# Row factors of three norms applied at eviction, their sums and rows inside the first four units, and context squares taken two a unit

**Trace summary.** How to read it: one execution, slowest core, us unless ns; L and a number is a source line. 1 busy time by engine, 2 the same in 40 slices (tenths; PEclk the granted TensorE clock), 3 DMA queues, 4 the chain that set the end, 5 groups by cost and what they waited for, 6 DMA issues and landing times.

```text
span 3151.4 us, 41933 instructions
## 1 busy us (share of the span) xinstructions
PE 2870.8 (91%) x15576; PEld 2323.1 (74%) x15576; DVE 1604.7 (51%) x2055; ACT 1086.8 (34%) x1593; POOL 1266.5 (40%) x689
## 2 busy tenths in 40 slices
PE   6999877989998998988878999999988989799997
PEld 6975634778777887766667888888876767687786
DVE  6864674353334254388854422313246976552424
ACT  4534222323223232235433522313242453253332
POOL 3442200424434181486632322222337773434443
PEclk9989898989999999999989999999989999899999
DMA  5226587323223233422121112111222211222221
GB/s 174 91 80 214 169 251 222 100 74 95 93 79 107 81 121 120 147 76 72 61 67 60 67 60 64 63 61 60 74 81 97 71 61 62 93 80 94 93 92 69
DMA packets 116017, 306.80 MB, mean 97 GB/s; under 512 B 36128, under 2 KB 44448, under 8 KB 115232
## 3 DMA queue, kind: packets, MB, share of 16 engines
q1 hardware_dynamic: 87008, 286.06, 27.8%
q10 hardware_dynamic: 28864, 18.76, 2.2%
HBM read 294.95 MB, written 7.45 MB: 96 GB/s over the span
## 4 chain that ended last, share of the span: by engine, by line
PE 72%; DVE 13%; DVEq 5%; ACT 3%; DMA 2%; issue 2%; ACTq 1%; SPq 1%; POOL 0%; POOLq 0%
PE ps L284 35%; PE ps L314 18%; PE ps L305 6%; DVE co L2043 4%; PE ps L1751 2%; DVEq L2044 2%; PE ps L2154 2%; PE ps L664 1%; DMA wraw<-w_ada 1%; DVE sm L2019 1%; DVE pex L2028 1%; DMA wraw<-stream 1%; DVE mv L2233 1%; PE ps L1755 1%; PE ps L1756 1%
## 5 line engine op out<-in xcount | busy, mean ns | idle before, releaser
L245 POOL TENSOR_TENSOR wlo<-wraw,whi 128x1024 fp32r<-128x1024 f32 x373 | 925.6, 2490 | 1707.5 <-ACT whi L237 1706.0
L237 ACT ACTIVATE whi<-wraw 128x1024 fp32r<-128x1024 f32 x373 | 392.6, 1055 | 554.4 <-PE ps L314 174.5
L284 PE MATMUL ps<-xhi,whi 128*128 128x512 f32 (+1 forms) x1328 | 469.8, 370 | 1.7 <-issue 1.7
L284 PE MATMUL ps<-xlo,whi 128*128 128x512 f32 (+1 forms) x1328 | 470.6, 371 | 0.0
L284 PE MATMUL ps<-xhi,wlo 128*128 128x512 f32 (+1 forms) x1328 | 334.0, 371 | 0.0
L284 PEld LDWEIGHTS ps<-xhi,whi 128*128 128x128 f32 x1328 | 240.5, 188 | 48.1 <-issue 2.7
L284 PEld LDWEIGHTS ps<-xlo,whi 128*128 128x128 f32 x1328 | 240.5, 188 | 44.5
L284 PEld LDWEIGHTS ps<-xhi,wlo 128*128 128x128 f32 x1328 | 232.3, 188 | 44.8
L2043 DVE SCALAR_TENSOR_TENSOR co<-ub,vec,co 128x512 f32<-128x512 f32 (+1 forms) x216 | 251.7, 1205 | 5.4 <-issue 0.4
L1024 DVE SCALAR_TENSOR_TENSOR res<-ps,mod,res 128x512 f32 (+1 forms) x64 | 47.6, 748 | 260.0 <-PE ps L305 151.4
L2140 POOL TENSOR_TENSOR co<-co,ct 128x512 f32<-128x512 f32 (+1 forms) x144 | 164.0, 1139 | 20.7 <-issue 0.4
(11 more groups left out here) (390 smaller groups left out, 5723.7 us busy)
## 6 DMA issues: line engine op xcount, KB each, us to landing
wraw<-stream SPq DMA_DIRECT2D x425, 512.0 KB, 3.4
wraw<-w_ada SPq DMA_DIRECT2D x96, 512.0 KB, 4.9
biasb<-attn_bias ACTq DMA_DIRECT2D x32, 256.0 KB, 3.2
xin<-x0T SPq DMA_DIRECT2D x4, 528.0 KB, 6.9
s_u<-uk ACTq DMA_DIRECT2D x8, 264.0 KB, 3.4
res<-x0T ACTq DMA_DIRECT2D x1, 2048.0 KB, 8.6
s_y<-yk ACTq DMA_DIRECT2D x64, 32.0 KB, 4.4
yf<-s_y SPq DMA_DIRECT2D x8, 256.0 KB, 2.9
```

Source lines behind the costliest of these rows:

```text
L237: act.activation(whi[:, s], wraw[:, s], ACT.Copy).then_inc(hi_done[s], 1)
L245: pool.tensor_tensor(wlo[:, s], wraw[:, s], whi[:, s].bitcast(F32), ALU.subtract).then_inc(lo_done[s], 1)
L284: last = pe.matmul(ps[:, bank, 0:b - a], w[:, s, kt], x[:, kt, c0 + a:c0 + b], start=start, stop=stop)
```

**Timings so far.**

| | before |
|---|---|
| profiled execution, its time | 3153.16 us |
| its span | 3151.4 us, mean granted clock 0.958 |
| PE busy | 2870.8 us (91%) |
| DVE, ACT, POOL busy | 1604.7, 1086.8, 1266.5 us |
| chain that ended last, by engine | PE 72%, DVE 13%, DVE's queue 5%, ACT 3% |
| DVE addition of a product (L1022) | x48, mean 687 ns |
| weight split, high part on ACT (L237) | x373, mean 1055 ns |
| weight split, low part on POOL (L245) | x373, mean 2490 ns |

**Reference program.**

```python
def _rmsnorm(x, g):
    y = x * lax.rsqrt(jnp.mean(x * x, axis=-1, keepdims=True) + 1e-5)
    return y * g

y = y * jax.nn.silu(z)                      # end of _ssd_mixer
y_ssd = _rmsnorm(y, g_ssd)                  # norm "ssd"
...
v = y @ w_glu + b_glu                       # end of _s5_mixer
y_s5 = _rmsnorm(v[..., :1024] * jax.nn.sigmoid(v[..., 1024:]), g_s5)   # norm "s5"
...
h = h + jnp.concatenate([y_ssd, y_s5], -1) @ w_out
m = _rmsnorm(h, g_mlp) @ w_up               # norm "mlp"
h = h + jnp.square(jax.nn.relu(m)) @ w_down
```

**Patch.** The norm's row factor is the same for all features of a token, so it commutes with the product. For the norms "ssd", "s5" and "mlp" the high and low parts are now made of the tile times its gain alone. The sums over partitions are issued inside the quad after its third tile (`early`), the rows before its tail (`between`), and the row multiplies the product when VectorE takes it out of PSUM: by one more operation in `add_unit_dve`, and in the MLP by max(x, 0) * row, which takes the place of ScalarE's Relu; the square moves from VectorE to ScalarE. In "s5" the parts are made tile by tile within the GLU. In "ssd" the sums of the first two chunks leave their place ahead of the last chunk's products. The first of the MLP's four rounds is unrolled out of the loop. In the last round the squares of the context are taken two a unit in the first four units, in place of one a unit in eight. The loads of the next four units go ahead of those for the S5 part.

```diff
 def pe_quad(...):
         for kt in range(tail):
+            if early and kt == 3:
+                early()
...
+        if between:
+            between()
         for j in range(R):
             product(j, wlo, xh, tail - 1)
...
+    def raw_hi_act(act, n, kt, src, g, dst):
+        act.activation(dst[:, kt, 0:SEQ], src(kt), ACT.Copy, scale=g(kt)).then_inc(n_hi.sem, 1)
+    def raw_row_dve(dve, n):
+        r = norm_row_dve(dve, n, SEQ)
+        dve.tensor_copy(nrs[:, 0:SEQ], r)
+        dve.drain()
+        return nrs[:, 0:SEQ]
+    def raw_lo_dve(dve, n, kt, src, g, hi, lo):
+        dve.wait_ge(n_hi.sem, n_hi.past("hi", hi_before[n] + kt))
+        dve.scalar_tensor_tensor(lo[:, kt, 0:SEQ], src(kt), g(kt), hi[:, kt, 0:SEQ].bitcast(F32), ALU.mult, ALU.subtract).then_inc(n_lo.sem, 1)
...
 def ssd_pe(pe):
-        pe.wait_ge(d_wm.sem, d_wm.past("wm", 2 * (NCH - 2)))
-        for c in (1, 2):
-            ssd_sums_pe(pe, c)
         for g in range(2):
             ssd_y_pe(pe, NCH - 1, g)
         ada_turn(pe, 2)
-        for c in (NCH - 2, NCH - 1):
-            ssd_sums_pe(pe, c)
...
 def add_unit_dve(..., r=None):
         dve.wait_ge(unit_done[s], rnd + 2)
+        if r is not None:
+            dve.tensor_tensor(ps[:, s, 0:T], ps[:, s, 0:T], r, ALU.mult)
+            dve.drain()
...
+    def out2_act(act):
+        for m in range(NT):
+            split_hi(act, U_OUT2 + m + R)
+            if m:
+                norm_square(act, n, m - 1, rsrc, SEQ, added)
+        s, rnd = slot(U_OUT2 + NT - 1)
+        act.wait_ge(unit_done[s], rnd + 2)
+        for kt in range(NT):
+            added(act, kt)
+            raw_hi_act(act, n, kt, rsrc, g1("g_mlp"), xhi)
+        norm_square(act, n, NT - 1, rsrc, SEQ, added)
+        norm_root_act(act, n, SEQ, "eps5")
+    def out2_dve(dve):
+        r = raw_row_dve(dve, NORM["s5"])
+        for m in range(NT):
+            add_unit_dve(dve, U_OUT2 + m, 0, 0, m, res, SEQ, r=r)
+            if m:
+                norm_add(dve, n, m - 1, SEQ)
+        dve.drain()
+        for kt in range(NT):
+            raw_lo_dve(dve, n, kt, rsrc, g1("g_mlp"), xhi, xlo)
+        norm_add(dve, n, NT - 1, SEQ)
+        norm_rec_dve(dve, n, SEQ)
+    def raw_pe(pe, U, n, xh, xl, sums):
+        pe_quad(pe, U, 0, 0, xh, xl, SEQ, early=sums, between=lambda: norm_rows_pe(pe, NORM[n], SEQ), **normed(n))
+        for j in range(R):
+            pe_unit(pe, U + R + j, 0, 0, xh, xl, SEQ)
...
 def mlp_act: (one round)
-                act.activation(rl[:, m % 2], ps[:, s, :], ACT.Relu).then_inc(acc_free[s], 1)
+                act.activation(rv[:, m % 2], rl[:, m % 2], ACT.Square).then_inc(m_v.sem, 1)
                 split_hi(act, U_FF + m + R, c, 4)
                 act.activation(hhi[:, m], rv[:, m % 2], ACT.Copy).then_inc(m_h.sem, 1)
-                if c is LAST:
-                    norm_square(act, first, m, context.src, CTX, lambda e, kt: e.wait_ge(s_c, 16))
+                for kt in (2 * m, 2 * m + 1) if c is LAST and m < 4 else ():
+                    norm_square(act, first, kt, context.src, CTX, lambda e, kt: e.wait_ge(s_c, 16))
 def mlp_dve: (one round)
-                dve.tensor_tensor(rv[:, m % 2], rl[:, m % 2], rl[:, m % 2], ALU.mult).then_inc(m_v.sem, 1)
+                dve.scalar_tensor_tensor(rl[:, m % 2], ps[:, s, :], 0.0, r, ALU.max, ALU.mult).then_inc(acc_free[s], 1)
...
 SyncE's loads:
+            segment(U_OUT1 + R, U_OUT1 + R, R)
             sp.wait_ge(s_kept, 16)
             sp.wait_ge(n_lo.sem, n_lo.past("lo", 2 * NT - 1))
             sp.dma_start(ks[:, :], pd).then_inc(s_back, 16)
...
-            segment(U_OUT1 + R, U_OUT1 + R, U_ADA - U_OUT1 - R)
+            segment(U_GLU, U_GLU, U_ADA - U_GLU)
```

More of the change, by code:

```diff
@@ L305, in second, with pe_quad @@
         return pe.matmul(ps[:, R + s, 0:CTX], w[:, s, kt], part[:, kt], start=start, stop=stop)
-    def pe_quad(pe, g, i, rb, xh, xl, T, nk=8, hi=None, lo=None, wide=False, c0=0, more=None, between=None, held=None):
+    def pe_quad(pe, g, i, rb, xh, xl, T, nk=8, hi=None, lo=None, wide=False, c0=0, more=None, between=None, held=None, early=None):
         tail = nk - 2
@@ L433, in norm_hi_act @@
     def norm_hi_act(act, n, kt, T, shift=None, dst=None, one=False):
-        act.wait_ge(n_t.sem, n_t.past("t", hi_before[n] + kt))
+        act.wait_ge(n_t.sem, n_t.past("t", t_before[n] + kt))
         b = shift(kt) if shift else 0.0
         act.activation((x1 if one else (dst or (xhi, xlo))[0])[:, kt, 0:T], ntt[:, kt % 2, 0:T], ACT.Identity, bias=b).then_inc(n_hi.sem, 1)
+    def raw_hi_act(act, n, kt, src, g, dst):
[8 more added lines that the diff above has]
+        dve.scalar_tensor_tensor(lo[:, kt, 0:SEQ], src(kt), g(kt), hi[:, kt, 0:SEQ].bitcast(F32), ALU.mult, ALU.subtract).then_inc(n_lo.sem, 1)
     def norm_pe(pe, n, T):
@@ L516, in build @@
             "c1a": 9, "l1a": 10, "l1b": 11, "final2": 12}
-    hi_before, lo_before, done, kept_lo = [], [], 0, 0
+    RAW = ("ssd", "s5", "mlp")
+    hi_before, lo_before, t_before, done, kept_lo, scaled_done = [], [], [], 0, 0, 0
     for name in NORM:
+        t_before.append(scaled_done)
+        scaled_done += 0 if "final" in name or name in RAW else NT
         hi_before.append(done)
@@ L522, in build @@
         kept_lo += 0 if "final" in name or name == "c0a" else NT
+    g1 = lambda name: (lambda kt: colr(name, 1, kt))
+    rsrc = lambda kt: res[:, kt]
     def normed(name):
@@ L804, in ssd_sums_pe @@
         for kt in range(NT):
-            last = pe.matmul(ps[:, 0, c - 1:c], xbc[:, kt, chunk(c)], ones[:, 0:1], start=kt == 0, stop=kt == NT - 1)
+            last = pe.matmul(ps[:, 4, c - 1:c], xbc[:, kt, chunk(c)], ones[:, 0:1], start=kt == 0, stop=kt == NT - 1)
         if c == NCH - 1:
@@ L882, in ssd_square_act @@
         else:
-            act.wait_ge(d_gd.sem, d_gd.past("g"))
+            act.wait_ge(d_gd.sem, d_gd.past("g", 1))
         act.activation(xbc[:, 0:NT, chunk(c)], Y[:, :, chunk(c - 1)], ACT.Square).then_inc(d_sq.sem, 1)
@@ L904, in ssd_act @@
         ada_cols(act, 2)
+        for kt in range(NT):
+            act.wait_ge(d_gd.sem, d_gd.past("g", 1))
+            raw_hi_act(act, NORM["ssd"], kt, ysrc, g1("g_ssd"), hhi)
         ssd_square_act(act, NCH - 1)
@@ L1005, in ssd_dve @@
             y = Y[:, 4 * g:4 * g + 4, chunk(c - 1)]
-            ins = dve.tensor_tensor(y, y, zs[:, 4 * g:4 * g + 4, chunk(c - 1)], ALU.mult)
-        ins.then_inc(d_gd.sem, 1)
+            dve.tensor_tensor(y, y, zs[:, 4 * g:4 * g + 4, chunk(c - 1)], ALU.mult).then_inc(d_gd.sem, 1)
         dve.drain()
+        for kt in range(NT):
+            raw_lo_dve(dve, NORM["ssd"], kt, ysrc, g1("g_ssd"), hhi, hlo)
     ysrc = lambda kt: Y[:, kt]
@@ L1015, in add_pe, with add_unit_dve @@
         loop(pe, n - 1, lambda i: [pe_unit(pe, U + R + j, i, 1, xh, xl, T, nk, more=more) for j in range(4)])
-    def add_unit_dve(dve, g, i, rb, m, dst, T, gate=None, other=None):
+    def add_unit_dve(dve, g, i, rb, m, dst, T, gate=None, other=None, r=None):
         s, rnd = slot(g, i, rb)
         dve.wait_ge(unit_done[s], rnd + 2)
+        if r is not None:
+            dve.tensor_tensor(ps[:, s, 0:T], ps[:, s, 0:T], r, ALU.mult)
+            dve.drain()
         d = dst[:, m, 0:T]
@@ L1475, in glu_act @@
             if m:
+                out_done(act, m - 1)
+                raw_hi_act(act, n, m - 1, src, g1("g_s5"), xhi)
                 norm_square(act, n, m - 1, src, SEQ, out_done)
+        out_done(act, NT - 1)
+        raw_hi_act(act, n, NT - 1, src, g1("g_s5"), xhi)
         norm_square(act, n, NT - 1, src, SEQ, out_done)
+        norm_root_act(act, n, SEQ, "eps5")
     def glu_dve(dve):
+        n, src = NORM["s5"], lambda kt: s5o[:, kt]
         for m in range(NT):
@@ L1488, in glu_dve, with raw_sums_ssd @@
             if m:
-                norm_add(dve, NORM["s5"], m - 1, SEQ)
-        norm_add(dve, NORM["s5"], NT - 1, SEQ)
+                raw_lo_dve(dve, n, m - 1, src, g1("g_s5"), xhi, xlo)
+                norm_add(dve, n, m - 1, SEQ)
+        dve.drain()
+        raw_lo_dve(dve, n, NT - 1, src, g1("g_s5"), xhi, xlo)
+        norm_add(dve, n, NT - 1, SEQ)
+        norm_rec_dve(dve, n, SEQ)
+    def out2_act(act):
+        n = NORM["mlp"]
+        added = lambda e, kt: e.wait_ge(acc_free[(U_OUT2 + kt) % R], read_out(U_OUT2 + kt))
+        for m in range(NT):
[4 more added lines that the diff above has]
+        act.wait_ge(unit_done[s], rnd + 2)
+        for kt in range(NT):
+            added(act, kt)
+            raw_hi_act(act, n, kt, rsrc, g1("g_mlp"), xhi)
+        norm_square(act, n, NT - 1, rsrc, SEQ, added)
+        norm_root_act(act, n, SEQ, "eps5")
+    def out2_dve(dve):
+        n = NORM["mlp"]
+        r = raw_row_dve(dve, NORM["s5"])
+        for m in range(NT):
+            add_unit_dve(dve, U_OUT2 + m, 0, 0, m, res, SEQ, r=r)
+            if m:
+                norm_add(dve, n, m - 1, SEQ)
+        dve.drain()
+        for kt in range(NT):
```

(76 more changed lines are left out.)

**Predicted.** TensorE was taken to bound the kernel, standing still at each norm. Gains of 10 (s5), 6 (mlp), 9 (context) and 4 us (ssd) sum to 29, less 2 for evictions: 3128 us, 8 in 10 between 3110 and 3146 us.

**Effect.** The kernel now needs 0.82% more time.

| | before | after |
|---|---|---|
| median of the runs compared | 3147.7 us (3140.21 to 3154.74) | 3171.22 us (3165.61 to 3184.13) |
| ratio, 95% interval | | 1.0082 (1.0065 to 1.0099) |
| profiled execution, its time | 3153.16 us | 3177.93 us |
| its span, mean granted clock | 3151.4 us, 0.958 | 3176.1 us, 0.952 |
| PE busy | 2870.8 us | 2879.5 us |

The account below looks back on a forecast made before the run.

Parts of the forecast that it names:

- I take 2 off for evictions: Whole kernel: 2 us taken off the 29 us sum for evictions, arriving at 3128 us.
- The s5 norm: TensorE's 11.5 us gap and 3.1 us of slow clock at the s5 norm: 10 us won.
- The mlp norm: TensorE's 11.1 us gap and 2.7 us of clock at the mlp norm: 6 us won.
- The context norm: TensorE's 8.3 us wait for the last sum of squares goes, with some clock loss: 9 us won.
- The ssd norm: Scaling, root and rows leave the path, partition sums move into the quad, VectorE gets eight more multiplies: 4 us won.
- The other side that was named: Sixteen multiplies beside GpSimd splits take 2.4 us each, 38 us on VectorE's path: 3164 us; slower by over 0.5% 0.05.

**Why the prediction was wrong.**

The forecast was 3128 us, 29 us won at the norms less 2 us for evictions. Measured were 3171.22 us against 3147.7 us, a loss of 0.8%.

**The main cause, and the step that failed: "I take 2 off for evictions".** This was the price of all the added work at eviction, and no working stands behind it. The new order of evictions in the MLP cost some 50 to 58 us. With the changed order of evictions put into the kernel before, and nothing else, that kernel went from 3145.88 to 3203.52 us. With the next eviction alone moved ahead of the low part in the changed kernel, which cuts the ring described below, the changed kernel fell to 3123.51 us, 28 us under its runs of before, and the mlp norm with the MLP's rounds took 54.3 us less. With the MLP part of the change undone and the rest kept, it took 3124.58 us.

The mechanism: the change moved the first step of an eviction from ScalarE to VectorE, the engine that also makes the last one. (An eviction here takes a finished product out of PSUM, squares it and splits it into a high and a low part.) Before, ScalarE could take the next unit out of PSUM without waiting for the low part of the unit before. After, one engine's order closes a ring: evict 0.68 us, square, split the next weight, round (on ScalarE from 705.56 to 707.66 us), low part 2.48 us, evict again; two turns take 10.8 us in place of 7.95 us.

Why that reaches TensorE could have been worked out from the trace of before. A weight's split stands in each turn, and the second quad of a round needs the splits of turns five to eight. The first quad's units end 1.6 us apart and the next four take 5.53 us each, so TensorE reaches the second quad 3 x 1.6 + 4 x 5.53 = 26.9 us after the first unit. Seven turns must fit into that, 3.85 us a turn. The kernel before took 3.97 us a turn in the middle of the round and just kept up: ScalarE had idled only 0.30 us for TensorE when it took out the eighth unit. The kernel after takes 5.4 us: seven turns are 37.6 us, 10.7 us too many, and TensorE stood 11.5 us in the first round (2.19 + 4.94 + 4.39). The matmuls of a round also ran at a granted clock of 0.93 in place of 1.00, 3.6 us more, so that a round took 104.0 us in place of 89.8 us. The short wait of the kernel before (0.93 us) is no sign of a full ring: it is what the last unit's eviction and the split behind it take, and with the ring cut it was 1.69 us, though VectorE then idled 4.24 us ahead of the eighth eviction. Cutting the ring doesn't give back everything: the first three rounds each still took 0.7 to 0.8 us more than in the kernel before.

**The s5 norm** (10 us forecast): 10.8 us in the trace. The standstill was 1.7 us, where 1.8 us were allowed, the sums and rows took 1.7 us of 2.3 us, and the clock was at 1.00 throughout. **The mlp norm** (6 us): 5.3 us. The gap to the first product and the wait for the first low part made 2.3 + 1.5 us, where 4 us were allowed, and the sums and rows took 1.7 us of 2.3 us; but the clock was lost as before (granted 0.67 up to 686 us), about 3 us where 1.5 us were allowed. The mechanism was right for both. Neither norm's part was timed alone: these gains are read from traces.

**The context norm** (9 us): with its squares taken two a unit in the kernel before, and nothing else, 5.2 us in the trace, and 3144.24 us against 3151.56 us, which the spread doesn't settle. The wait of 8.3 us went, but the waits for split weights grew by 2.6 us, probably because the doubled squares slow the first turns of the last round. In the changed kernel with the ring cut, the last round took 91.0 us in place of 100.4 us, 9.3 us less, so with room in the turns the forecast size was reached.

**The ssd norm** (4 us): no gain that the traces can show. The start of the GLU's quad, which comes after it, lies at 527.64, 532.79 and 536.02 us in three kernels without its change and at 529.15, 531.92, 534.43 and 535.17 us in four with it. The quad began 11.7 us earlier, but the partition sums took 11.03 us inside it and the clock stayed low around them, so it ended 3.25 us later than before (343.84 to 348.70 us in the three kernels without the change, 343.82 to 351.95 us in the four with it); then VectorE's tables for S5 set the pace. An effect of a few us either way can't be told from this, and the ssd part was not timed alone.

**The other side that was named** (sixteen multiplies beside GpSimd splits, 2.4 us each, 3164 us) came near the time by luck, not by the cause. In the trace of the changed kernel none of the sixteen multiplies, which read PSUM and the row, took more than 0.70 us, also beside a split (the one at 348.80 us, the split from 348.35 us on), and with all sixteen kept and the MLP part undone the kernel took 3124.58 us, 27 us under its runs of before.

Without the evictions the forecast's terms make 29 us. The traces give 10.8 us for s5, 5.3 us for mlp, 5.2 us (alone) to 9.3 us (ring cut) for the context and nothing readable for ssd, 21 to 25 us. With the ring cut the kernel won 28 us (18 to 35 us by its interval). So ssd was put too high or stays open, and the one term that turned a gain into a loss was the evictions.

**What to carry to other kernels.**

When a step moves to another engine, write down each engine's order over two turns and look for a ring: if the first and the last step of an item stand on one engine, every step between them is in series, and the time of a turn is their sum, not the largest. Compare that sum with what the slack allows over a whole round, from the first item to the first use of the last one; here four units come almost at once, and it was 3.85 us, not the 5.5 us that a unit takes by itself. Look in the trace of before at how long the engine that evicts idles ahead of its last eviction: 0.30 us means that there is no room left. A short wait of TensorE behind the last unit doesn't tell, as it is there with a full ring and with an open one. And one line moved in an engine's order can be worth more than the change itself: 3171 us as changed, 3124 us with the next eviction ahead of the low part, 3148 to 3152 us before.

**What the runs showed of the hardware.**

VectorE's operation on two SBUF tensors is held beside the GpSimd's weight split, and the one with an operand in PSUM isn't. The low part (`hlo<-rv,hhi`, both in SBUF) took 2415 to 2495 ns in all 32 cases of the changed kernel, while POOL split a weight, and mostly 0.69 us (median; at most 1.30 us) where the high part came ahead of the split. The eviction `rl<-ps,nrs`, with one operand in PSUM, never took more than 693 ns, not even where the next eviction came ahead of the low part and so fell into a split:

```profile
702.58 5.28 POOL L245 TENSOR_TENSOR wlo<-wraw,whi 128x1024 fp32r<-128x1024 f32 x2 [0.35 <-ACT whi L237]
702.70 0.68 DVE L1636 SCALAR_TENSOR_TENSOR rl<-ps,nrs 128x512 f32<-128x512 f32 x1
```

A scalar_tensor_tensor on two SBUF tensors was held as well, here in the timeline of the kernel after, 620 to 636 us:

```profile
626.88 2.40 POOL L245 TENSOR_TENSOR wlo<-wraw,whi 128x1024 fp32r<-128x1024 f32 x1 [3.56 <-ACT whi L237]
...
627.44 2.38 DVE L457 SCALAR_TENSOR_TENSOR xlo<-s5o,vec,xhi 128x512 fp32r<-128x512 f32 x1 [0.34 <-ACT xhi L445]
...
630.71 0.75 DVE L457 SCALAR_TENSOR_TENSOR xlo<-s5o,vec,xhi 128x512 fp32r<-128x512 f32 x1
```

The Trainium skill, GPSIMD Engine Reference, section Specifications, says that the GpSimd shares its SBUF interfaces with VectorE and contends with VectorE instructions that have two SBUF inputs; these rows agree (2.38 us beside the split, 0.75 us without one).

While 64 matmuls of one column, each behind a weight load of 128 columns, filled TensorE without a gap (11.03 of 11.03 us), the granted clock was 0.61 (1.00 is the level of 2.4 GHz, half of it that of 1.2 GHz), between stretches of 0.70 and 0.76 with 512 columns a matmul; only from 344.66 us on was it 1.00. The windows of the kernel after, with the busy times of PE, PEld, DVE, ACT and POOL, then the clock, the DMA share and GB/s:

```profile
312.00:322.85 10.85, 10.44 (x35) 8.39 (x35) 7.23 (x10) 6.88 (x10) 0.00 (x0) 0.70 0.89 324
322.85:333.88 11.03, 11.03 (x66) 11.03 (x64) 0.00 (x0) 0.00 (x0) 0.00 (x0) 0.61 0.05 20
333.88:344.66 10.78, 10.78 (x38) 8.66 (x39) 0.18 (x1) 0.26 (x1) 0.00 (x0) 0.76 0.31 51
344.66:352.00 7.34, 7.34 (x38) 6.18 (x38) 4.89 (x8) 3.22 (x4) 3.65 (x2) 1.00 0.04 4
```

The same stretch of sums took from 8.87 to 11.03 us in four kernels with the same code there.
